# The opening of an encoder kernel in another order: transposes by token tile, scaling and gate weights moved

## The diff under test

Four statements of the opening move. TensorE transposes the first six chunks token tile by token tile, each as its tile has landed, ahead of the sum of squares, instead of chunk by chunk with all three tiles awaited (three chunks before the sum and three behind it). ScalarE asks for the gate weights behind the first square, and casts them behind the reciprocal root. VectorE writes the third diagonal behind one copy instead of two, copies the fourth chunk and scales the first two chunks ahead of the low part of the gate weights, and so scales the second chunk directly behind the first.

```diff
@@ TensorE, opening @@
-                for i in range(3):
-                    x_chunk(i)
+                for t in range(3):
+                    pe.wait_ge(x_loaded[t], 16)
+                    for i in range(6):
+                        last = nc.tensor.transpose(bank[X_BANK[i]][:, t * P:(t + 1) * P],
+                                                   xs[:, t, i * P:(i + 1) * P], ident[:, :])
+                        if t == 2:
+                            last.then_inc(x_t, 1)
                 input_sum(0)
-                for i in range(3, 8):
+                for i in range(6, 8):
                     x_chunk(i)
@@ ScalarE @@
-            act.dma_start(gate_raw[:, :, 0:16], w_in[0][:, :, 3072:3088]).then_inc(gate_w_loaded, 16)
             log_exp_table()
             act.wait_ge(consts, 4)
-            for t in range(3):
-                input_square(t)
+            input_square(0)
+            act.dma_start(gate_raw[:, :, 0:16], w_in[0][:, :, 3072:3088]).then_inc(gate_w_loaded, 16)
+            input_square(1)
+            input_square(2)
             act.wait_ge(first_raw, 16)
             nc.scalar.copy(w_hi[0][:, 0:4, :], raw[0][:, 0:4, :]).then_inc(first_hi, 1)
+            norm_rstd(0, 0)
             act.wait_ge(gate_w_loaded, 16)
             act.wait_ge(gw_zero, 1)
             for a in range(2):
...
                 nc.scalar.copy(dst, src).then_inc(gw_hi, 1)
-            norm_rstd(0, 0)
@@ VectorE @@
             input_chunk(0)
+            input_diagonal(2)
             input_chunk(1)
-            input_diagonal(2)
             input_chunk(2)
             dve.wait_ge(first_hi, 1)
             V.tensor_tensor(w_lo[0][:, 0:4, :], raw[0][:, 0:4, :], w_hi[0][:, 0:4, :].bitcast(F32), ALU.subtract
                             ).then_inc(first_lo, 1)
+            input_chunk(3)
+            scaled(0)
+            scaled(1)
             for a in range(2):
                 dve.wait_ge(gw_hi, a + 1)
...
                 V.tensor_tensor(lo, src, hi.bitcast(F32), ALU.subtract).then_inc(gw_lo, 1)
-            input_chunk(3)
-            scaled(0)
             dve.wait_ge(hi_ready, 1)
             V.tensor_tensor(h_lo[:, 0, halves[0]], norm_chunk(0, 0, 0), h_hi[:, 0, halves[0]].bitcast(F32), ALU.subtract
                             ).then_inc(lo_ready, 1)
             input_chunk(6)
-            scaled(1)
             input_chunk(7)
             scaled(2)
```

## What the kernel has to compute

```python
def _rmsnorm(x, g):
    xf = x.astype(jnp.float32)
    y = xf * lax.rsqrt(jnp.mean(xf * xf, axis=-1, keepdims=True) + EPS)
    return (y * g.astype(jnp.float32)).astype(x.dtype)
...
def _mlstm_mixer(h, w_in, b_gate, head_g, w_out):
    proj = h @ w_in
    q, k, v, o, gt = jnp.split(proj, [MLSTM_QK, 2 * MLSTM_QK, 2 * MLSTM_QK + MLSTM_V,
                                      2 * MLSTM_QK + 2 * MLSTM_V], axis=-1)
...
def _trunk(x, ...):
    for i in range(DEPTH):
        h = _rmsnorm(x, norm_mix_g[i])
        j = i // N_MIXERS
        if i % N_MIXERS == 0:
            x = x + _mlstm_mixer(h, mlstm_w_in[j], mlstm_b_gate[j], mlstm_head_g[j], mlstm_w_out[j])
        else:
            x = x + _gla_mixer(h, ...)
        h = _rmsnorm(x, norm_ffn_g[i])
        x = x + _swiglu(h, ffn_w_gu[i], ffn_w_down[i])
    return _rmsnorm(x, norm_final_g)
```

## Baseline

| what | value |
|---|---|
| time, median of 3 runs | 1704.15 us (1703.87 to 1704.66) |
| the profiled execution: its own time, its span | 1704.88 us, 1703.2 us |
| TensorE (PE) busy, share of the span | 1674.4 us, 98% |
| VectorE (DVE) busy | 1268.0 us, 74% |
| ScalarE (ACT) busy | 865.6 us, 51% |
| GpSimd (POOL) busy | 197.9 us, 12% |
| PE busy in 0 to 8 us | 0.24 us |
| PE busy in 8 to 22.5 us | 11.42 us (2.15 + 3.36 + 1.81 + 4.10) |
| PE busy in 22.5 to 35 us | 12.45 us |
| PE busy in 35 to 60 us | 25.00 us |
| mean busy share of the DMA engines in 0 to 5, 5 to 8, 8 to 10.4, 10.4 to 14 us | 0.59, 1.05, 1.10, 1.03 |

### Its profile

The page is one execution under the profiler, slowest core; times in us unless marked ns, Lnnn a source line. Parts: engine busy times, 40 slices in busy tenths (PEclk is TensorE's granted clock), DMA queues, the critical chain, the costliest instruction groups (busy, mean ns, idle before and its releaser), DMA issues.

```text
span 1703.2 us, 26544 instructions
## 1 busy us (share of the span) xinstructions
PE 1674.4 (98%) x9882; PEld 1638.9 (96%) x9882; DVE 1268.0 (74%) x2327; ACT 865.6 (51%) x1661; POOL 197.9 (12%) x228
## 2 busy tenths in 40 slices
PE   7999999999999999999999999999999999999998
PEld 6999989999999999999999999999999999999998
DVE  6874455369789898989488867533888888888875
ACT  5534555244455555555455547641545555555553
POOL 3101111420000000000200024344000000000003
PEclk9999999999999999999999999999999999999999
DMA  5320001502213131212232100141121212112112
GB/s 176 124 71 29 26 26 50 176 13 87 75 38 112 38 106 43 88 50 88 93 124 70 55 26 26 50 173 32 38 96 47 87 63 85 64 63 87 63 62 87
DMA packets 109007, 123.82 MB, mean 73 GB/s; under 512 B 4753, under 2 KB 105169, under 8 KB 108625
## 3 DMA queue, kind: packets, MB, share of 16 engines
q1 hardware_dynamic: 107824, 122.07, 21.7%
q10 hardware_dynamic: 1056, 0.07, 0.0%
HBM read 112.69 MB, written 9.44 MB: 72 GB/s over the span
## 4 chain that ended last, share of the span: by engine, by line
PE 81%; DVE 13%; ACT 2%; issue 2%; DMA 1%; POOL 0%; SPq 0%; DVEq 0%; ACTq 0%; POOLq 0%
PE bank L569 80%; DVE xT L2000 4%; DVE w_lo L1951 3%; DVE raw L1936 1%; DVE s_tmp L1939 1%; DVE s_tmp L1933 1%; DMA raw<-in_mlstm_w_out_dram 1%; ACT u_five L1361 1%; DVE raw L1963 0%; DVE w_lo L1915 0%; DMA xs<-in_x_prompt_dram 0%; DVE xT L2243 0%; ACT w_hi L1258 0%; PE bank L1237 0%; ACT w_hi L1302 0%
## 5 line engine op out<-in xcount | busy, mean ns | idle before, releaser
L569 PE MATMUL bank<-y_parts,w_hi 128*128 128x384 f32 x1992 | 514.7, 338 | 2.3 <-issue 1.0
L569 PEld LDWEIGHTS bank<-y_parts,w_hi 128*128 128x128 f32 x1992 | 359.8, 188 | 6.0 <-issue 1.3
L569 PE MATMUL bank<-h_hi,w_hi 128*128 128x384 f32 x1040 | 353.3, 340 | 3.9 <-DVE w_lo L1915 1.2
L569 PE MATMUL bank<-h_lo,w_hi 128*128 128x384 f32 x1040 | 350.7, 337 | 0.0
L569 PE MATMUL bank<-h_hi,w_lo 128*128 128x384 f32 x1040 | 350.6, 337 | 0.0
L569 PE MATMUL bank<-y_parts,w_lo 128*128 128x384 f32 x984 | 331.0, 336 | 0.0
L1302 ACT CAST w_hi<-raw 128x512 fp32r<-128x512 f32 (+1 forms) x420 | 225.2, 539 | 155.7 <-PE bank L569 155.4
L1951 DVE TENSOR_TENSOR w_lo<-raw,w_hi 128x512 fp32r<-128x512 f32 (+1 forms) x420 | 241.2, 585 | 76.4 <-ACT w_hi L1302 75.0
L569 PEld LDWEIGHTS bank<-h_hi,w_hi 128*128 128x128 f32 x1040 | 195.5, 188 | 8.2 <-DVE w_lo L1915 2.0
L569 PEld LDWEIGHTS bank<-h_lo,w_hi 128*128 128x128 f32 x1040 | 195.5, 188 | 0.6
L569 PEld LDWEIGHTS bank<-h_hi,w_lo 128*128 128x128 f32 x1040 | 195.5, 188 | 0.3
(11 more groups left out here) (307 smaller groups left out, 2877.4 us busy)
## 6 DMA issues: line engine op xcount, KB each, us to landing
raw<-in_ffn_w_gu_dram SPq DMA_DIRECT2D x44, 1024.0 KB, 5.1
raw<-in_ffn_w_down_dram SPq DMA_DIRECT2D x40, 512.0 KB, 3.4
raw<-in_gla_w_in_dram SPq DMA_DIRECT2D x12, 1024.0 KB, 5.3
raw<-in_mlstm_w_in_dram SPq DMA_DIRECT2D x11, 1024.0 KB, 5.3
x_keep<-xT SPq DMA_DIRECT2D x2, 3072.0 KB, 9.7
xT<-x_keep SPq DMA_DIRECT2D x8, 768.0 KB, 6.1
raw<-in_mlstm_w_out_dram SPq DMA_DIRECT2D x4, 1024.0 KB, 6.9
raw<-in_gla_w_out_dram SPq DMA_DIRECT2D x4, 1024.0 KB, 6.2
```

The lines of the kernel that those rows point to most:

```text
L569: return nc.tensor.matmul(out, lhsT, rhs, start=start, stop=stop, skip_group_check=chained)
```

## Measured

New time over old: 1.0016, so close to no change.

The kernel became slower: 1707.14 us median of 16 runs (1706.02 to 1708.5) against 1704.68 us for the kernel before (16 runs, 1703.87 to 1705.53), 2.46 us more. The ratio is 1.0016 with a 95% interval of 1.0009 to 1.0023; the ratios given here lie 0.01 to 0.03% above the quotients of the medians beside them. The profiled execution has a span of 1706.7 us; it took 1708.5 us, the longest of the 16.

What follows compares the result with a forecast made beforehand. The prediction took TensorE to bound the kernel from the first product on, leaving only its idle opening to win: 1704.15 less 0.9 is 1703.25, taken as 1703.3 us, range 1702.1 to 1704.5.

Steps and rivals of the forecast that it cites:

- The front of the opening: Opening, before the first scaling: earlier transposes, third diagonal at about 9.2 us; sum of squares, root and first scaling 0.9 us forward.
- The second scaling right behind the first: Opening, chunks 2 and 3: second chunk's products about 1.4 us forward, but the win becomes a longer TensorE wait at chunk 3.
- The landing of the gate weights: Opening, gate weights' DMA: 7.5 us to land when asked for at 1.44 us, now asked for at about 5.7 us.
- its case on the other side: Opening: gate weights landing at 13.2 us delay copies and first high part; first product about 0.4 us late, end about 1704.7 us.
- the rival: Opening, from the experiments: tile-by-tile transposes empty TensorE too early, its clock falls, half-rate products are the loss; no chance given.

## Looking back

### Why the prediction was wrong

The prediction said 1703.3 us (1702.1 to 1704.5), 0.9 us faster; the kernel took 1707.14 us, 2.46 us slower than before. The main cause is that the gate weights, asked for later, landed at 15.38 us, and the first product and everything behind it waits for their cast. With their request alone put back to its old place the kernel took 1703.36 us against 1704.32 us for the kernel before; with the late request alone in the kernel before it took 1707.77 us. So by the medians the late request costs 3.45 us in the old order and 3.42 us in the new one (2.46 us lost with it, 0.96 us won without it, each against the kernel before of its own series). Below, positions are those of one traced execution of each kernel.

**The front of the opening: right.** The prediction had the earlier transposes and the earlier third diagonal bring the first scaling forward by 0.9 us. In the changed kernel it came forward by 1.98 us (13.39 to 11.41 us), but one part of that came from the late request itself: the third token tile was squared at 7.22 us, in the two other runs with a late request at 7.16 and 7.12 us, and at 8.00 us in the kernel before, 7.90 and 7.70 us in the two runs with an early request. With the request put back the first scaling came at 12.31 us, 1.08 us forward, near the 0.9 us of the prediction.

**The second scaling right behind the first: right in kind.** It was said to win early chunks and to turn into a longer wait at chunk 3, with everything behind it moving by the same 0.9 us. With the request put back, TensorE waited 0.99 us there, where the kernel before had waited 0.41 us. But the wait ended 1.59 us earlier (22.55 to 20.96 us) and the last long stretch of matmuls, near the end of the kernel, began 1.84 us earlier (1658.26 to 1656.42 us), so in the traces the chain behind moved further than said. The medians of the same two kernels differ by 0.96 us, which is not clear of the interval, so the size of this gain is not settled.

**The landing of the gate weights: the step that failed.** The main sum of the prediction gave the later request no term; its case on the other side assumed 5.7 us as the time of asking, as late as 13.2 us for landing, a first product 0.4 us late and 1704.7 us in all. That was the right mechanism with a size too small. The request went out at 4.68 us, while the first square ran, and took 10.70 us where the prediction had carried over the 7.5 us of the early request. That time was taken in a stretch that began with empty DMA engines (mean share 0.59 in 0 to 5 us); now they were busy all along (share 1.02 to 1.16 between 5 and 14 us). The first product started 2.41 us late (17.70 against 15.29 us). In three runs with a late request the landing took 10.7, 10.6 and 10.5 us, in three with an early one 7.5, 7.8 and 7.6 us. The Trainium skill, in "DMA: Bandwidth & Descriptors", section "Queues, rings and completion order", says that each DMA engine takes turns between the queues that have work for it, a packet at a time. That fits a small request that lands late beside megabytes of another queue; no run here shows the turns themselves, and why it took 3 us longer in particular stays open.

**TensorE's clock: left out of the sum.** TensorE had nothing to do from 10.44 to 17.70 us. Its granted clock fell to half at about 12.4 us and rose again between 22.4 and 22.8 us, so the first chunks ran at half rate: the first product took 0.66 us instead of 0.41 us. With the gap filled by idle transposes and the request still late, the clock stayed at 1.00 and the last long stretch of matmuls came 1.13 us earlier, up to 0.26 us of it because the weights landed earlier in that run. The new order is not needed for this either: with the late request alone in the kernel before, TensorE idled 4.82 us and the clock fell to 0.50 too. The Trainium skill, in "TensorE: Matmul & The Clock Gate", section "Part 1: The HAM clock gate", says that the default state is throttled, at half the clock, and that activity releases it. The trace agrees on the fall in the gap and the rise under the products, with 0.50 and 1.00. The length of the gap alone does not decide it here: the clock had fallen 1.96 us after the last work, while with the request put back 3.31 us without work passed at 1.00; no run here shows what does.

**The sum as the traces show it**, by the start of the last long stretch of matmuls: the new order with the request early wins 1.84 us; the late request costs 3.14 us at full clock (1659.56 less 1656.42), and 1.13 us more without the idle transposes. Together that is 2.43 us lost. That the medians give nearly the same, 2.46 us, is in part chance: they split it into 0.96 us won and 3.42 us lost. So the rival, that the transposes by tile and their gap were to blame, falls: with that order kept and the request early, the loss was gone, and with the old order and the request late it was there (3.45 us). Of the half clock as the whole cause, at most 1.13 of the 4.27 us is left.

### What to carry to other kernels

A small transfer that everything behind it needs is worth asking for before the large ones: here the same 64 KB took 7.5 to 7.8 us when asked for at 1.44 us, and 10.5 to 10.7 us when asked for at about 4.6 us, behind the loads of the tokens and weights. So the old time to landing should not be carried over to a later request, even if the step that uses it has been moved later too. When work is moved ahead of a wait, look at how long TensorE is left empty behind it: here a wait of 7.26 us was paid once as idle time and once more at half rate, while one of 3.31 us was not paid at half rate.

### What the runs showed of the hardware that was not expected

The end of the kernel varies by more than a microsecond that the opening's own rows do not show. From the end of the last copy of VectorE to the end of the span it took 5.43 us before (1703.2 less 1697.77), 6.49 us in the changed kernel, 5.48 us with the late request alone and 5.66 us with the request put back, but 4.46 us with idle transposes added to that and 4.43 us with the idle transposes and the late request. The DMA queues from 1690 us on of the run with the request put back, and then of the run that adds idle transposes (queue, kind: packets, MB, share of 16 engines):

```profile
q1 hardware_dynamic: 1728, 3.15, 41.5%
q8 instruction: 1, 0.02, 0.5%
```

```profile
q1 hardware_dynamic: 1728, 3.15, 41.8%
```

All four traces without idle transposes have one packet of the instruction queue among the output stores, and both traces with idle transposes have none. In the run with the request put back the stores fall to 53 GB/s in one half-microsecond slice of that time, from some 370 around it. The idle transposes lengthen TensorE's program, which may have moved that fetch out of the stores; that was not tried by itself. The 1.20 us between 5.66 and 4.46 us is about the 1.24 us by which the two medians differ though their traces agree to 0.01 us at the last long stretch; with one trace of each, that the packet is the cause is argued and not shown. The 6.49 us of the changed kernel has the same single packet, so more than the packet moves this end, and what does stays open.

The times of the kernels with idle transposes also lay closer together: with 48 of them 11 runs lay within 0.42 us (1705.12 to 1705.54) and with 18 of them within 0.94 us, while the 11 runs with the request put back spread over 2.32 us. Why is not shown.

The column of the granted clock may also miss something at the start. With the request put back it reads 1.00 from the first microsecond on, yet the six transposes at 7.92 us took 0.26 us each (1.54 us) and the six at 10.21 us only 0.14 us each (0.82 us), close to the ratio of the two clock levels. That TensorE ran its first transposes at half rate is thus likely; no run here tests it.
